# One fixed SBUF map, loads issued a stage early, and a three-threshold search in an encoder block on eight cores

### What does this kernel compute?

```python
h   = rms_norm(x, norm1_g)
qa, ka, va, qn, kn, vn, ga, gn = split(h @ w_in)      # widths 768 x3, 512 x3, 1024 x2
qa, ka = rotary(rms_norm(qa)), rotary(rms_norm(ka))   # per head of 64
# dilated sliding-window attention, 3 groups of 4 heads, (window, dilation) =
# (128,1), (512,4), (2048,16); groups merged by their softmax denominators
y_a = merge(groups) @ w_dil_branch
# neighbourhood attention on a 64 x 64 grid, 8 heads, window 8 x 16, relative bias
y_b = neighbourhood(rms_norm(qn), rms_norm(kn), vn, na_rpb) @ w_na_branch
x   = x + (sigmoid(ga) * y_a + sigmoid(gn) * y_b) @ w_out
# expert choice: each of 16 experts takes its 512 best tokens of the sequence
h2  = rms_norm(x, norm2_g)
aff = softmax(h2 @ w_router)
gates, idx = top_k(aff.T, 512)
xin = h2[idx]
y   = (silu(xin @ w_gate) * (xin @ w_up)) @ w_down
x   = x.at[idx].add(y * gates)
```

### What was edited?

All tiles of A to E get fixed byte offsets (`place`), laid out so that the next stage's first tiles lie in room that is already free. With that, loads are issued earlier: the first pair and first V of C at the first gate item of B; the mask `negm`, the first two bias tables, the first V half and two pairs of D during C; `wr`, `g2r`, two gate tiles and WO of E during D. The V of D goes to the two V tiles of C in two halves of 32 transfers each, on the queue of C, where before one full tile took 32 transfers on ScalarE's queue. The engines enter C and D by waits on what they read, no longer by a wait for the whole stage. The projection issues a rewriting piece for every third item and no longer for every second; D issues seven after each of six heads, and what is left behind the load of WO. F runs 14 rounds, each of which tests three thresholds and quarters the interval: two counts on VectorE, one by a Sign on ScalarE, two more products on TensorE, a maximum on VectorE. In G the down product goes by token block, the scatter of a block waits for that block alone, the down weights of an f32 expert are issued behind the scatter, and the compaction of a coming expert stands in the middle of the gate and up products.

```diff
-N_BISECT = 28
+
+N_ROUND = 14
...
+C_B8N = C_SUM4 + 16
+C_TOTAL = C_B8N + 128
...
+        def place(off, name, shape, dtype):
+
+            with ExitStack() as t:
+                if off:
+                    sbuf(t, "gap", [128, off // 2], BF16)
+                return sbuf(t, name, shape, dtype)
+
+        def places(off, step, name, n, shape, dtype):
+            return [place(off + step * i, "%s%d" % (name, i), shape, dtype) for i in range(n)]
...
+        cosT = place(16 * KB, "cosT", [128, S], F32)
+        sinT = place(48 * KB, "sinT", [128, S], F32)
+        wbf = places(0, 4 * KB, "wbf", 4, [128, 8, CW], BF16)
+        vst = places(32 * KB, 2 * KB, "vst", NVST, [128, 4, CW], BF16)
+        hT = place(64 * KB, "hT", [128, 8, S], BF16)
...
+            if kd == 'd':
+
+                c_st_d = list(c_st)
...
-                    if n % 2 == 0:
+                    if n % 3 == 0:
...
+                    if nm == 'ga' and off == 0 and n == first_of[ci]:
+                        C_early(e)
...
+        def B_read(e):
+
+            e.wait_ge(b_sig, c_g)
+            e.wait_ge(b_nrm, c_q)
+            e.wait_ge(b_ln, c_q)
+            e.wait_ge(b_t2, nd[NB - 1])
+            e.wait_ge(b_vact, c_va)
+            e.wait_ge(b_vdve, c_vd)
+
...
+        yAT = place(0, "yAT", [128, 2, S], BF16)
+        qD = places(16 * KB, 16 * KB, "qD", 2, [128, S], BF16)
+        kD = places(24 * KB, 16 * KB, "kD", 2, [128, S], BF16)
+        Vg = places(48 * KB, 16 * KB, "Vg", 2, [128, 32, 256], BF16)
...
+        def C_early(e):
+
+            e.wait_ge(b_t1, nd[NB - 1])
+            e.wait_ge(b_t2, nd[NB - 1])
+            for k in range(NSTG):
+                e.wait_ge(stg_st[k], 16 * c_st_d[k])
+            for k in range(NVST):
+                e.wait_ge(vst_st[k], 16 * ((NB1 // 4 + NVST - 1 - (k - 1) % NVST) // NVST))
+            C_load_pair(e, 0)
+            C_load_V(e, 0)
+
         def C_sp(e):
             B_done(e)
-            C_load_pair(e, 0)
-            C_load_V(e, 0)
             C_load_pair(e, 1)
             C_load_V(e, 1)
             C_load_pair(e, 2)
@@ -735,9 +780,13 @@
             C_load_V(e, 2)
             C_load_pair(e, 4)
             C_load_pair(e, 5)
+            D_load_V(e, 0)
+            D_load_pair(e, 0)
+            D_load_pair(e, 1)
+            D_load_V(e, 1)
 
         def C_pe(e):
-            B_done(e)
+            B_read(e)
             e.wait_ge(cstb_rdy, 2)
             for i in range(NC_ + 1):
...
+            e.wait_ge(b_mm, NB)
+            e.dma_start(out=negm[:], in_=negm_d).then_inc(nm_ld, 16)
+            for h in range(2):
+                D_load_bias(e, h)
             for w in range(40):
                 e.wait_ge(c_win, w + 4)
                 convert_next(e, 1)
+                if w == 15:
+                    e.wait_ge(nm_ld, 16)
+                    D_bias(e, 0)
+                    D_bias(e, 1)
 
...
+        q2, k2 = qD, kD
+        negm = place(80 * KB, "negm", [128, NA_ECOLS], BF16)
+        Eh = places(O_EH, 8288, "Eh", 4, [128, NA_ECOLS], BF16)
+        O_D = O_EH + 4 * 8288
...
+            else:
+                e.wait_ge(c_s, end_c[4 + hp])
...
+        def D_load_V(e, half):
+
+            e.wait_ge(c_win, 32 if half == 0 else NWIN)
+            for m in range(4):
+                for a in range(8):
+                    e.dma_start(out=Vg[1 - half][a * 16:(a + 1) * 16, :, :].rearrange("j (i m) c -> j m i c", m=4)[:, m],
+                                in_=v_d[:, 768 + half * 256:768 + half * 256 + 256].rearrange("(i a m j) c -> a m j i c", a=8, m=4, j=16)[a, m]).then_inc(vn_ld[half], 16)
+
         def D_sp(e):
             C_done(e)
-            for hp in range(4):
-                D_load_pair(e, hp)
+            e.dma_start(out=wr[:], in_=wr_d.rearrange("(c p) e -> p c e", p=128)).then_inc(wr_ld, 16)
+            e.dma_start(out=g2r[:], in_=g2_d).then_inc(wr_ld, 16)
+            D_load_pair(e, 2)
+            D_load_pair(e, 3)
+
+            for tb in range(2):
+                e.wait_ge(d_s, 32 * (3 + tb))
+                load_gates(e, tb)
 
         def D_load_bias(e, h):
 
...
+        def D_bias(e, h):
+
+            e.wait_ge(nb_ld[h % 4], 16 * (h // 4 + 1))
+            e.tensor_tensor(out=Eh[h % 4][:], in0=Eh[h % 4][:], in1=negm[:], op=ALU.add).then_inc(d_eh, 1)
+
         def D_pool(e):
             C_done(e)
-            e.dma_start(out=negm[:], in_=negm_d).then_inc(nm_ld, 16)
-            for h in range(4):
+            for h in range(2, 4):
                 D_load_bias(e, h)
             e.dma_start(out=PA[:], in_=wa_d.rearrange("(c p) n -> p c n", p=128)).then_inc(br_ld, 16)
             e.dma_start(out=PB[:], in_=wb_d.rearrange("(c p) n -> p c n", p=128)).then_inc(br_ld, 16)
-            e.wait_ge(nm_ld, 16)
-            for h in range(8):
+            for h in range(2, 8):
                 if h >= 4:
                     D_load_bias(e, h)
-
-                e.wait_ge(nb_ld[h % 4], 16 * (h // 4 + 1))
-                e.tensor_tensor(out=Eh[h % 4][:], in0=Eh[h % 4][:], in1=negm[:], op=ALU.add).then_inc(d_eh, 1)
-                if h >= 3:
-                    convert_next(e, 6)
+                D_bias(e, h)
+                convert_next(e, 7)
+
+            e.wait_ge(d_blk, 18)
+            for c in range(8):
+                e.dma_start(out=WO[:, c, :], in_=wo_d[c * 128:(c + 1) * 128, :]).then_inc(wo_ld, 16)
             convert_next(e, N_CONV)
 
         def D_pv(e, n, part, blk, fresh, first, last):
@@ -965,14 +1041,14 @@
                     for s_ in range(2):
...
         def D_pe(e):
-            C_done(e)
+            e.wait_ge(c_exp, NC_)
...
+                        e.wait_ge(c_y, NWIN)
+                        e.wait_ge(c_d, NWIN)
+                    if n % 64 == 0:
+                        e.wait_ge(vn_ld[n // 64], 16 * 32)
...
         def D_act(e):
-            C_done(e)
-            for m in range(4):
-                for a in range(8):
-                    e.dma_start(out=Vn[a * 16:(a + 1) * 16, :, :].rearrange("j (i m) c -> j m i c", m=4)[:, m],
-                                in_=v_d[:, 768:1280].rearrange("(i a m j) c -> a m j i c", a=8, m=4, j=16)[a, m]).then_inc(vn_ld, 16)
+            e.wait_ge(c_rd, 16)
...
+        def load_gates(e, tb):
+            if tb >= 2:
+                e.wait_ge(e_m, 32 * (tb - 1))
+            e.dma_start(out=sg[tb % 2][:],
+                        in_=sgT_d[:, tb * 512:(tb + 1) * 512].rearrange("(o p) t -> p o t", p=128)).then_inc(sg_ld[tb % 2], 16)
+
         def E_sp(e):
             e.wait_ge(d_att, NBLK)
-            e.dma_start(out=wr[:], in_=wr_d.rearrange("(c p) e -> p c e", p=128)).then_inc(wr_ld, 16)
-            e.dma_start(out=g2r[:], in_=g2_d).then_inc(wr_ld, 16)
             for u in range(NU):
...
-            for c in range(8):
-                e.dma_start(out=WO[:, c, :], in_=wo_d[c * 128:(c + 1) * 128, :]).then_inc(wo_ld, 16)
...
-            load_gates(0)
-            load_gates(1)
...
+            base = cst[:, C_IOTA + 1:C_IOTA + 4]
+            step(e.memset(got[0][:], 0.0))
+            e.tensor_scalar(out=mid[:], in0=base, scalar1=0.25, scalar2=None, op0=ALU.mult).then_inc(f_mid, 1)
+            e.wait_ge(f_mid, 1)
 
             e.wait_ge(f_ts, 1)
...
+            for r in range(N_ROUND):
+                g0, g1_ = got[r % 2], got[(r + 1) % 2]
+                for k in range(2):
+                    e.tensor_scalar(out=ge[k][:], in0=affS[:], scalar1=mid[:, k:k + 1], scalar2=0.0, op0=ALU.is_ge, op1=ALU.add,
+                                    accum_out=cntp[:, k:k + 1]).then_inc(f_cnt, 1)
+                e.wait_ge(f_tot, r + 1)
+
+                step(e.scalar_tensor_tensor(out=g0[:, 0:3], in0=totp[:, 0:3], scalar=float(CAP), in1=mid[:], op0=ALU.is_ge, op1=ALU.mult))
+                e.tensor_reduce(out=g1_[:, 3:4], in_=g0[:], axis=AX.X, op=ALU.max).then_inc(f_lo, 1)
+                e.wait_ge(f_lo, r + 1)
+                if r + 1 < N_ROUND:
+                    e.scalar_tensor_tensor(out=mid[:], in0=base, scalar=0.25 ** (r + 2), in1=g1_[:, 3:4].to_broadcast([128, 3]),
+                                           op0=ALU.mult, op1=ALU.add).then_inc(f_mid, 1)
+                    e.wait_ge(f_mid, r + 2)
...
+            e.wait_ge(f_as, 1)
+            for r in range(N_ROUND):
+                e.wait_ge(f_mid, r + 1)
+                if r:
+                    e.wait_ge(f_tot, r)
+                e.activation(out=gea[:], in_=affS[:], func=AF.Sign, scale=-1.0, bias=mid[:, 2:3], accum_out=cnta[:]).then_inc(f_cnta, 1)
+
...
+                e.matmul(totp[:, 2:3], lhsT=cst[:, C_B8:C_B8 + 128], rhs=cst[:, C_IOTA + 256:C_IOTA + 257], start=True, stop=False)
+                e.wait_ge(f_cnta, r + 1)
+                e.matmul(totp[:, 2:3], lhsT=cst[:, C_B8N:C_B8N + 128], rhs=cnta[:], start=False, stop=True)
+                e.wait_ge(f_cnt, 2 * (r + 1))
+                e.matmul(totp[:, 0:2], lhsT=cst[:, C_B8:C_B8 + 128], rhs=cntp[:], start=True, stop=True).then_inc(f_tot, 1)
...
```

(112 more changed lines are left out.)

82 lines of the change are left out of this document (17 added, 65 removed).

### What does the profiler show before the change?

One profiled execution on the slowest core, in us unless ns is written; L12 is line 12 of the kernel. 1 busy time (PEld: TensorE's weight loads), 2 busy tenths in 40 slices (PEclk: granted clock), 3 DMA queues, 4 the chain that ended last, 5 costly groups with the idle time before them and its releaser, 6 DMA issues.

```text
span 2518.3 us, 43359 instructions; the slowest of 8 cores (2438.9 to 2518.3 us)
## 1 busy us (share of the span) xinstructions
PE 2048.0 (81%) x14744; PEld 1111.8 (44%) x14905; DVE 969.5 (38%) x1563; ACT 973.3 (39%) x1663; POOL 668.4 (27%) x722
## 2 busy tenths in 40 slices
PE   5899999966997597318865999524998999999996
PEld 4754444643443254205433666322444444444443
DVE  3469874410000156504444777454322232322210
ACT  4567788612332354306641444301322232222231
POOL 3246651211111011051413333203123122213111
PEclk9999999988999797559987999856999999999998
DMA  9789999999999796483606775651767979698974
GB/s 229 235 117 134 141 142 159 149 126 160 160 165 139 187 150 126 106 174 81 132 10 189 235 235 202 198 116 50 216 181 133 229 189 228 184 196 167 234 134 67
DMA packets 202885, 403.29 MB, mean 160 GB/s; under 512 B 15792, under 2 KB 92592, under 8 KB 191024
## 3 DMA queue, kind: packets, MB, share of 16 engines
q0 software_dynamic: 95072, 176.30, 47.9%
q1 hardware_dynamic: 86480, 203.24, 29.6%
q10 hardware_dynamic: 21120, 20.97, 2.6%
HBM read 419.43 MB, written 169.87 MB: 234 GB/s over the span
## 4 chain that ended last, share of the span: by engine, by line
PE 57%; DMA 15%; DVE 8%; SPq 5%; issue 5%; POOL 3%; ACTq 3%; ACT 3%; DVEq 0%; POOLq 0%
PE ps_psA L411 14%; PE ps_psG L1618 7%; PE ps_psG L1624 7%; PE ps_psG L1636 7%; DMA out<-sb_yst,sb_idx_all 5%; PE ps_psX L1239 4%; SPq L393 4%; PE ps_psA L407 3%; ACTq L1018 3%; DMA sb_Eh<-nabias 2%; PE ps_psE L1254 2%; DMA sgT<-sb_stg 2%; SPq L714 2%; DVE sb_yAT L859 1%; DMA sb_wbf<-w_in 1%
## 5 line engine op out<-in xcount | busy, mean ns | idle before, releaser
L411 PE MATMUL ps_psA<-sb_hT,sb_wbf 128*128 128x512 bf16 x2253 | 524.6, 381 | 27.9 <-ACT sb_stg L525 19.0
L411 PEld LDWEIGHTS ps_psA<-sb_hT,sb_wbf 128*128 128x128 bf16 x2304 | 226.1, 98 | 291.5 <-issue 31.9
L1618 PE MATMUL ps_psG<-sb_xinT,sb_wgu 128*128 128x512 bf16 x991 | 248.4, 388 | 13.3 <-ACT sb_yst L1673 6.9
L1624 PE MATMUL ps_psG<-sb_xinT,sb_wgu 128*128 128x512 bf16 x1011 | 246.6, 387 | 8.7 <-issue 7.9
L1701 DVE TENSOR_TENSOR sb_actT<-sb_sa,ps_psG 128x512 bf16<-128x512 f32 x128 | 87.8, 688 | 394.0 <-PE ps_psG L1624 316.9
L1636 PE MATMUL ps_psG<-sb_wdn,sb_actT 128*128 128x512 bf16 x992 | 222.7, 382 | 8.9 <-ACT sb_yst L1673 5.9
L1661 ACT ACTIVATE sb_sa<-ps_psG 128x512 f32<-128x512 f32 x128 | 75.8, 597 | 362.9 <-PE ps_psG L1618 285.9
L1552 POOL DMA_INDIRECT out<-sb_yst,sb_idx_all x64 | 101.0, 1578 | 418.8 <-issue 309.0
L407 PE MATMUL ps_psA<-sb_wbf,sb_hT 128*128 128x256 bf16 x1280 | 157.0, 284 | 31.9 <-ACT sb_vst L380 22.0
L1624 PEld LDWEIGHTS ps_psG<-sb_xinT,sb_wgu 128*128 128x128 bf16 x1024 | 101.5, 99 | 134.8 <-issue 19.3
L1618 PEld LDWEIGHTS ps_psG<-sb_xinT,sb_wgu 128*128 128x128 bf16 x1024 | 100.7, 99 | 136.5 <-issue 24.0
(11 more groups left out here) (156 smaller groups left out, 3195.5 us busy)
## 6 DMA issues: line engine op xcount, KB each, us to landing
sb_wgu<-wcv SPq DMA_DIRECT2D x40, 1024.0 KB
sb_xt<-x SPq DMA_DIRECT2D x64, 512.0 KB, 6.3
wcv<-w_gate POOLq DMA_DIRECT2D x80, 256.0 KB, 13.6
qkT<-sb_stg SPq DMA_DIRECT2D x80, 256.0 KB, 10.9
wcv<-w_up POOLq DMA_DIRECT2D x80, 256.0 KB, 13.0
wcv<-w_down POOLq DMA_DIRECT2D x80, 256.0 KB, 13.6
sb_wdn<-wcv SPq DMA_DIRECT2D x20, 1024.0 KB
sgT<-sb_stg SPq DMA_DIRECT2D x64, 256.0 KB, 16.6
```

What stands on the lines that cost most here:

```text
L411: ins = e.matmul(ps[:], lhsT=wb_[:, c, j * 128:(j + 1) * 128], rhs=hT[:, c, tb * 512:(tb + 1) * 512], start=(c == 0), stop=(c == 7))
L1618: ins = e.matmul(pa[:], lhsT=wgu[2 * k_][:, c, fsl], rhs=xT[:, c, :], start=(c == 0), stop=(c == 7))
L1624: ins = e.matmul(pu[:], lhsT=wgu[2 * k_ + 1][:, c, fsl], rhs=xT[:, c, :], start=(c == 0), stop=(c == 7))
```

### How fast was the old version?

| | |
|---|---|
| time, median of 3 runs | 2662.97 us (2502.97 to 2789.48) |
| time of the profiled execution | 2519.91 us |
| span of the profiled core (core 4; all cores 2438.9 to 2518.3) | 2518.3 us |
| TensorE busy | 2048.0 us (81%) |
| VectorE, ScalarE, GpSimd busy | 969.5, 973.3, 668.4 us |
| mean granted TensorE clock of this core | 0.901 |
| chain that ended last, by engine | PE 57%, DMA 15%, DVE 8%, SPq 5%, issue 5% |

### What was expected?

It took TensorE as the limit inside projection and experts, but idle at the seams for late-issued loads. Gains of 193 us less 25 us of costs took 168 us off the profiled 2520, so 2352 us, range 2280 to 2490.

### Did it help?

Faster: a run takes 4.7% less time than it did.

The changed kernel took 2426.62 us (median of 4 runs, 2383.58 to 2486.97) against 2586.91 us (2502.97 to 2789.48) of the kernel before on the same chip. The ratio is 0.9532, 95% interval 0.941 to 0.9654: 4.7% faster. The ratio leaves out disturbed executions, which the two medians hold, so that it does not equal their quotient. The profiled executions went from 2519.91 to 2383.58 us, the span of the slowest core from 2518.3 (core 4) to 2382.0 us (core 0).

What follows compares the result with a forecast made beforehand.

Steps and rivals of the forecast that it cites:

- Entry to neighbourhood attention: Seam before neighbourhood attention: earlier first operands win 65 us; bias tables behind more rewriting pieces cost 15 us.
- Entry to dilated attention: Seam between projection and dilated attention: earlier first operands win 38 us; key waits inside, 41.6 us, shrink by 20.
- the early 4 MB: Early loads falling into the projection's gate-store stretch; named as a counterweight within its 25 us, given no separate size.
- Projection, 25 us: Projection, gate stores waiting at full DMA share: some 58 fewer rewriting pieces give 25 us despite 4 MB of early loads.
- The last 40 pieces in the merge: Merge: the last 40 rewriting pieces fall there and cost 10 us; earlier first operands at its entry win 25 us.
- Search, 15 us: Search: 28 waits of together 53.2 us become 14 longer rounds of some 3 us, giving back 15 us.
- The experts' order, 5 us: Experts: the reordering gives perhaps 5 us.
- The way to the other side: Neighbourhood attention and merge: 58 moved pieces serial at up to 4.8 us each, 280 us, about 2605 us; slower 0.03.

### Why the time fell by 4.7%, and what the prediction had right and wrong

The main cause is the early issue of neighbourhood attention's loads: mask, two bias tables, the V halves and two pairs of q and k leave during dilated attention. The stage fell from 277.9 to 237.5 us, the largest part of the 105.6 us by which the last down product came earlier (median of the eight cores in the profiled executions, 2458.4 to 2352.8 us). With these loads alone put back the kernel took 2448.32 us, ratio 0.9741 to the kernel before against 0.9532 with them early, and the last down product came 66.5 us later, at 2419.3 us. TensorE then waited 54.0 us in one piece for a bias table and 50.4 us for V at the stage's entry, on the slowest core; the kernel before had 55.9 and 32.6 us there, the changed one 30.1 us for a table and none for V.

The stage takes 312.0 us in the kernel with the late loads and not the 277.9 us of before: 34 us of the 74.5 only pay for what else is different in it. Two such things are in the diff, 64 V transfers of 64 KB on SyncE's queue in the place of 32 of 128 KB on ScalarE's, and more rewriting between the tables. The waits point to V for 16 us (33.9 to 50.1, medians of the cores) and to the tables for 9 (63.8 to 72.3); neither was tried alone.

Two things are smaller. The new order of the experts, with the place of their compactions and down loads, costs 21 us when it is put back alone, 14.3 in the experts and 7.2 ahead of them (ratio 0.9677). And the search fell by 25 us, which is read from its rounds and was not tried alone: 28 rounds of 2.43 us before (first count at 1625.7, end near 1694.4 us on core 4), 14 of 3.04 us after (1566.5 to 1609.8 us).

The other parts came to little in sum: 22 us won in the projection and 24 at the seam behind it, 12 lost in dilated attention and 23 in the merge. A prediction had been made of 168 us less, from 2520 to 2352 us; the profiled executions fell by 136 us, and the ratio says 4.7% where 6.7% was forecast. The direction was right, and the 2426.62 us lie in its range of 2280 to 2490 us, which was wide. That the sum missed by less than its two worst terms together is luck: the search and the experts gave some 30 us that it had not counted. By its terms:

- **Entry to neighbourhood attention, 65 us won, 15 lost again to the pace of the bias tables: right, 10 us short.** The stage went from 277.9 to 237.5 us, 40 against the net 50, and the tables stayed its pace: from the addition of the mask to the fifth table to that to the eighth it is 92 us on core 0 after and 79 us on core 4 before, 13 us of the 15 forecast as lost.
- **Entry to dilated attention 38 us, and 20 us of key waits inside it: the step that failed.** The seam did close (26.1 to 2.2 us) and the key waits fell (41.6 to 5.4 us), but the early 4 MB were counted as a small charge on the projection's term, and dilated attention did not get shorter but 12 us longer. With those loads alone put back the kernel took 2378.5 us (ratio 0.9485) and its end moved by 0.4 us: the seam grew by 30 us, the projection and dilated attention shrank by 16.6 and 14.5. The stretch into which the loads were moved already had a DMA share of 1.0, and TensorE waited there up to 27.0 us in one piece for a stage tile of the gate stores, at most 8.2 us with the loads put back.
- **Projection, 25 us from 58 fewer rewriting pieces, early loads included: right, though both of its sides were mis-sized.** The stage won 22 us. With the pieces back in it, it took 37.6 us more, so they are worth that much, and the early loads took 16 to 17 us of it.
- **The last 40 pieces in the merge, 10 us, against 25 us won at its entry: the second step that failed.** The merge grew from 284.8 to 307.4 us. Without pieces in it, it takes 260.4 us: the pieces cost 47, nearly five times the term. The 24 us between 260.4 and the 284.8 of before are near the 25 forecast for its early loads, which were not put back alone. Spreading the 40 pieces evenly over the merge recovered only 8.6 us: it is their amount, not their burst. VectorE's wait of 27.1 us for a gate tile, residual tiles of 24.6 and 20.7 us on the chain of core 4, and a mean clock of 0.76 in the first 97 us are how it shows.
- **Search, 15 us: right in kind, 10 too low.** The new round was judged well (3 us, measured 3.04), but the old cost was taken as the 53.2 us of TensorE's waits and not as 28 whole rounds of 2.43 us, 68 us. From its own figures, 53.2 less 14 rounds of 3 us, it should have said 11.
- **The experts' order, 5 us: mis-sized by a factor of four.** Putting the old order back alone costs 21 us. In the kernel before, ScalarE waited 45.5 us on core 4 for the store tile that the previous expert's scatter still read, and the stretches of 90 us that hold most of TensorE's stops behind it show a granted clock of 0.92 to 0.98. In the new order the scatter of each of the four tiles waits for that tile alone, and nearly every pair of experts takes 90.0 us at a clock of 1.00.

The way to the other side that was named, all moved pieces serial on the path at up to 4.8 us each, did not come: in the merge they cost 1.2 us each.

The early loads on SyncE's queue and the pieces on GpSimd's both lengthened TensorE's wait for the tiles of the projection's gate stores. It was at most 8.2 us in one piece with neither, up to 27.0 with the loads alone, up to 21.5 with the pieces alone and up to 52.0 with both, at a DMA share of 1.00 (loads alone) and 1.03 (both) in 120 us of it. The Trainium skill says in its page "DMA: Bandwidth & Descriptors", section "Issuing engines are not separate DMA queues", that transfers issued from SP, ACT and GpSimd share the same 16 DMA engines and interleave. This case agrees.

### What carries over to other kernels?

A load that is moved ahead of a seam wins what the seam cost less what it displaces where it lands, so the DMA share of the new place has to be read beside the idle time of the old one: at a share near 1.0 the 30 us won at the seam were all paid elsewhere, while dilated attention, bound by VectorE (busy 67.94 of its last 75 us before, at a DMA share of 0.32), took the next stage's loads for 7 us (197.5 to 204.9). Background transfers cost by their amount in a stage near a full share; before moving them, take the difference between a stage with and without them, in both places. For a serial loop, count the whole round and not one engine's wait in it.

### What did the runs show of the hardware that was not expected?

- The same program with the old order of experts ran that stage in 718 to 719 us on four cores and in 744 to 746 us on the other four, and in the kernel before in 718 to 761 us. The slowest core sets the time. What decides which core falls on which side stays open.
- Stops of TensorE cost more than their length. On core 3 with the old order its waits for a bank that ScalarE still had to empty come to 20 us, and the expert stage is 25 us longer than on that core after; its stretches of 90 us that hold most of the stops show a granted clock of 0.96 to 0.98, the others 1.00. The kernel before has one at 0.92, on core 4:

```profile
1840.00:1930.00 90.00, 80.45 (x411) 36.79 (x418) 24.23 (x29) 21.27 (x32) 16.18 (x15) 0.92 0.68 156
```

- In the first 97 us of the merge after, the mean granted clock was 0.76 of full speed, between the two levels of 1.2 and 2.4 GHz.
- One count by ScalarE's Sign with its sum (722 ns and 186 ns) took about as long as one by VectorE (745 and 83 ns), so that two more thresholds came for 0.6 us a round, 3.04 against 2.43 with one threshold.
